# Two-layer transformer kernel: a fifth weight place and an earlier token copy in the expert layers

**Profile.** One profiled execution on the slowest core, in us unless ns is written; L12 is line 12 of the kernel. 1 busy time (PEld: TensorE's weight loads), 2 busy tenths in 40 slices (PEclk: granted clock), 3 DMA queues, 4 the chain that ended last, 5 costly groups with the idle time before them and its releaser, 6 DMA issues.

```text
span 2242.9 us, 22765 instructions
## 1 busy us (share of the span) xinstructions
PE 1988.0 (89%) x8560; PEld 1085.0 (48%) x8560; DVE 817.7 (36%) x1579; ACT 394.3 (18%) x679; POOL 137.8 (6%) x139
## 2 busy tenths in 40 slices
PE   7999998888866999999999999999988888888782
PEld 4553335544434566666567776666553333233220
DVE  3426524421215455555645454223253111111015
ACT  2335531000002222222211101111110000000000
POOL 0001010221110000000000000000002111011000
PEclk9999998899998999999999999999989999899996
DMA  8412104699966111111112223222349999999982
GB/s 229 154 33 88 56 1 151 229 419 417 417 269 208 57 47 56 56 47 34 35 49 82 66 64 122 75 75 75 131 191 359 426 426 424 426 426 425 425 368 114
DMA packets 169278, 434.73 MB, mean 194 GB/s; under 512 B 25741, under 2 KB 129933, under 8 KB 143852
## 3 DMA queue, kind: packets, MB, share of 16 engines
q1 hardware_dynamic: 158212, 417.52, 48.7%
q0 software_dynamic: 10864, 16.08, 2.1%
q10 hardware_dynamic: 120, 0.03, 0.0%
HBM read 428.44 MB, written 24.74 MB: 202 GB/s over the span
## 4 chain that ended last, share of the span: by engine, by line
PE 36%; DMA 8%; DVE 4%; issue 1%; ACT 1%; SPq 0%; ACTq 0%; POOLq 0%; POOL 0%; DVEq 0%
PE bank L1960 9%; DMA stream<-in_w 6%; PE bank L2243 5%; PE bank L1477 5%; PE bank L1490 4%; PE bank L1478 4%; PE bank L2329 2%; PE bank L2041 2%; DMA work<-in_w 2%; PE bank L2070 1%; PE bank L2059 1%; PE bank L2023 1%; PE bank L2019 1%; DVE work L1551 1%; DVE xres L2670 0%
## 5 line engine op out<-in xcount | busy, mean ns | idle before, releaser
L1477 PE MATMUL bank<-stream,work 128*64 128x256 f32 (+1 forms) x960 | 327.9, 500 | 61.6 <-DMA stream<-in_w 32.4
L1478 PE MATMUL bank<-stream,work 128*64 128x256 f32 (+1 forms) x960 | 327.9, 500 | 0.0
L1638 PE MATMUL bank<-hT,stream 128*128 128x512 f32 x512 | 230.4, 593 | 1.3 <-DVE hT L1021 1.3
L1477 PEld LDWEIGHTS bank<-stream,work 128*64 128x64 f32 x960 | 136.6, 144 | 159.9 <-issue 74.7
L1581 DVE TENSOR_TENSOR work<-bank,work 64x512 f32<-64x512 f32 (+1 forms) x70 | 39.2, 559 | 428.1 <-ACT work L1536 428.1
L1478 PEld LDWEIGHTS bank<-stream,work 128*64 128x64 f32 x960 | 136.6, 144 | 85.9 <-issue 69.6
L1490 PE MATMUL bank<-stream,work 128*64 128x512 f32 x624 | 143.0, 603 | 32.0 <-DVE work L1584 31.9
L1638 PEld LDWEIGHTS bank<-hT,stream 128*128 128x128 f32 x512 | 93.4, 190 | 99.5 <-issue 98.0
L1536 ACT ACTIVATE work<-bank 64x512 f32<-64x512 f32 (+1 forms) x70 | 34.1, 488 | 490.8 <-PE bank L1478 490.8
L1960 PE MATMUL bank<-stream 128*128 128x256 f32 x480 | 113.1, 383 | 3.3 <-ACT work L1985 3.3
L2243 PE MATMUL bank<-work,stream 128*128 128x512 f32 x256 | 112.5, 592 | 0.0
(11 more groups left out here) (407 smaller groups left out, 2775.6 us busy)
## 6 DMA issues: line engine op xcount, KB each, us to landing
stream<-in_w SPq DMA_DIRECT2D x72, 2048.0 KB, 25.3
work<-in_w SPq DMA_DIRECT2D x20, 2048.0 KB, 26.5
stream<-in_w_in SPq DMA_DIRECT2D x68, 512.0 KB, 4.2
stream<-in_w_gate SPq DMA_DIRECT2D x32, 1024.0 KB, 19.1
stream<-in_w_up SPq DMA_DIRECT2D x32, 1024.0 KB, 24.9
stream<-in_w_down SPq DMA_DIRECT2D x24, 1024.0 KB, 23.8
hT<-in_w SPq DMA_DIRECT2D x10, 2048.0 KB, 30.1
stream<-in_w_in SPq DMA_DIRECT2D x16, 1024.0 KB, 5.4
```

Source lines behind the costliest of these rows:

```text
L1477: pe.matmul(bank[2 + s][other:other + 64, 0:m.ff], tokens, m.wg[slot][:, k, :], start=k == 0, stop=k == KD - 1)
L1478: last = pe.matmul(bank[2 + s][mine:mine + 64, 0:m.ff], tokens, m.wu[slot][:, k, :], start=k == 0, stop=k == KD - 1)
L1638: last = pe.matmul(bank[4 + c % 2][:, :], w_hg[:, c, k, :], hT[:, k, :], start=k == 0, stop=k == KD - 1)
```

**Starting point.**

| what | value |
|---|---|
| time, median of 3 runs | 2241.76 us (2236.18 to 2241.89) |
| profiled execution, its own time | 2244.68 us |
| its span | 2242.9 us |
| TensorE busy (matmul) | 1988.0 us, 89% |
| VectorE busy | 817.7 us, 36% |
| ScalarE busy | 394.3 us, 18% |
| GpSimd busy | 137.8 us, 6% |
| mean granted TensorE clock | 0.955 |
| DMA | 434.73 MB, mean 194 GB/s |

**Task.**

```python
def _hier_moe(x, w_group, b_group, w_router, b_router, w1, w3, w2):
    ...
    order = jnp.argsort(eid)
    e_sorted = eid[order]
    counts = jnp.zeros((N_EXPERTS_2,), jnp.int32).at[eid].add(1)
    ...
    rows = jnp.full((n_blocks * MOE_BLOCK,), t, jnp.int32).at[dest].set(tok[order])
    ...
    x_pad = jnp.concatenate([x, jnp.zeros((1, d), x.dtype)], 0)
    xb = x_pad[rows].reshape(n_blocks, MOE_BLOCK, d)

    def expert_block(args):
        xs, e = args
        return (jax.nn.silu(xs @ w1[e]) * (xs @ w3[e])) @ w2[e]

    yb = lax.map(expert_block, (xb, block_expert))
    y = yb.reshape(-1, d) * row_w[:, None].astype(x.dtype)
    return jax.ops.segment_sum(y, rows, num_segments=t + 1)[:t]
```

**Patch.** In layer 1 a fifth place for weights is laid over buffers that are free in the stage (half of `yg`, and `hT` for the down weights), and expert 4 is loaded into it after experts 2 and 3; a routing buffer moves to `xgT` for that. The last part of the routing, the order of the experts, becomes a function `order_dve` of its own, which runs after the copy of the first pair's tokens; the numbers of the tokens of pairs 1 and 2 are worked out before it. The load of the token list waits for the order, since it lies over a buffer of it. SyncE reads each expert number just before the load that needs it, and the count of spare blocks after the main pairs. Spare pairs use other places.

```diff
-                m.place.append(places(m.yg[:, NT, 0:D // 2] if layer == 1 else m.sg))
+                m.place.append(places(m.xgT[:, 1, 0:4, :].rearrange("p k t -> p (k t)") if layer == 1 else m.sg))
...
-                slots = ((in_stream(16384), in_stream(0), in_stream(6144), (stream[:, 12288:16384], flat(m.rows))) if layer == 1 else
+                slots = ((in_stream(16384), in_stream(0), in_stream(6144), (stream[:, 12288:16384], flat(m.rows)),
+                          (flat(m.yg[:, NT:, :]), flat(hT)[:, 0:n])) if layer == 1 else
...
                 if m.layer == 1:
-                    return (2 * b, q + 1), (2 * b + 1, q + 1)
+                    return tuple((2 - 2 * b + s, q - EXPERTS // 4 + 7 + b) for s in range(2))
...
             dve.tensor_copy(m.dest_i, m.dest.rearrange("p a b -> p (a b)")).then_inc(routed, 1)
+            for q in (1, 2):
+                dve.wait_ge(*after(numbered, m.past * 3 + q))
+                step(dve.tensor_scalar(m.first_f[:, q - 1:q], bank[6 - q][:, 0:1], float(SEQ), None, ALU.add))
+            dve.tensor_copy(m.first_i, m.first_f).then_inc(first_in[0], 1)
+
+        def order_dve(dve, m):
+            def step(ins):
+                ins.then_inc(*dve_own.up())
+                dve.wait_ge(*dve_own.now())
 
             step(dve.tensor_tensor(m.cmb, m.ove.unsqueeze(1).to_broadcast([P, SPARE, EXPERTS]),
...
             dve.tensor_copy(m.blk_i, m.blk).then_inc(routed, 1)
-            for q in (1, 2):
-                dve.wait_ge(*after(numbered, m.past * 3 + q))
-                step(dve.tensor_scalar(m.first_f[:, q - 1:q], bank[6 - q][:, 0:1], float(SEQ), None, ALU.add))
-            dve.tensor_copy(m.first_i, m.first_f).then_inc(first_in[0], 1)
...
             act.wait_ge(listed, 32 * NT * (m.past + 1))
+            act.wait_ge(routed, 2 * m.past + 2)
...
-                moves = [(n, e(), slot) for n, e, slot in moves]
+                known = []
                 for n, e, slot in moves:
+                    known.append(e())
                     sp.wait_ge(m.gu_done, n)
-                    load_gate_up(sp, m, e, slot)
-                for n, e, slot in moves:
+                    load_gate_up(sp, m, known[-1], slot)
+                for (n, _, slot), e in zip(moves, known):
                     sp.wait_ge(m.d_done, n)
                     load_down(sp, m, e, slot)
 
             def listed_expert(n):
+                sp.wait_ge(routed, 2 * m.past + 2)
                 return sp.value_load(m.blk_i[0:1, bass.ds(n, 1)], min_val=0, max_val=EXPERTS - 1)
...
+            turns(body)
             need = blocks_needed(sp, m)
-            turns(body)
...
             tokens_dve(dve, m, 0, 0, 6)
+            order_dve(dve, m)
             scale_rows()
...
             for e in (2, 3):
                 load_expert(sp, moe1, e, e)
+            load_gate_up(sp, moe1, 4, 4)
+            sp.wait_ge(lg_done, 1)
+            load_down(sp, moe1, 4, 4)
```

More of the change, by code:

```diff
@@ L1135, in __init__ @@
                 m.y_out = [sem(f"y_out{i}") for i in range(2)] if layer == 1 else [y_out20, y_out21]
-                m.gu_in = ((gains_in, 112), (bias_in, 32), (w_pair_in[0], 24 * PAIRS), (w_pair_in[1], 24 * PAIRS)) if layer == 1 else [
+                m.gu_in = ((gains_in, 112), (bias_in, 32), (w_pair_in[0], 24 * PAIRS), (w_pair_in[1], 24 * PAIRS), (ident_in, 16)) if layer == 1 else [
                     (hg_in[c], 16 * G_HEADS) for c in range(3)]
-                m.down_in = [(x_in[i], 16) for i in range(NT)] if layer == 1 else [
+                m.down_in = [*((x_in[i], 16) for i in range(NT)), (gain_in, 16)] if layer == 1 else [
                     (hg_in[3], 16 * G_HEADS), (hg_in[4], 16 * G_HEADS), (ret_in[0], 16 * R_HEADS)]
@@ L1393, in further @@
                 next_spare((i - PAIRS_MAIN + ahead) * 2, [(i * 2 + s + 1, slot) for s, (slot, _) in enumerate(m.spare_slots(i, q, b))])
+            turns(body)
             need = blocks_needed(sp, m)
-            turns(body)
             for j in range(ahead):
-                next_spare(2 * j, [(2 * (PAIRS_MAIN - ahead + j) + s + 1, slot) for s, (slot, _) in enumerate(m.spare_slots(PAIRS_MAIN + j, EXPERTS // 4, j))])
+                next_spare(2 * j, [(LAST_BLOCK[max(p for p in range(EXPERTS) if p % m.n_slots == slot)] + 1, slot)
+                                   for slot, _ in m.spare_slots(PAIRS_MAIN + j, EXPERTS // 4, j)])
             spare(sp, need, further)
```

**Predicted.** The prediction took expert weight loads to bound the expert stages. It summed 7.5 + 5.6 - 4 us in layer 1 and 5.4 in layer 2, 14.5 us off 2241.8, to 2227.5 us, range 2219 to 2236.

**Outcome.** Run time stayed within half a per cent, down by 0.18%.

The changed kernel takes 2236.22 us (median of 20 runs, 2232.69 to 2243.64) against 2240.97 us before in the same comparison. The ratio is 0.9982, with a 95% interval of 0.9975 to 0.9988: 4 to 5 us faster. The profiled execution has a span of 2232.8 us. That is 10.1 us less than the one shown of before, but 4.6 us of it lie between the two expert layers, in code that the change does not touch.

A forecast was written before the change was run, and what follows sets the result against it.

The forecast's parts named there:

- the net of the earlier copy in layer 1: Start of the layer 1 expert stage: TensorE starting 5.6 us earlier, less 4 us taken off for a gap.
- That the weight stream bounds the stages, so that bytes taken out of it shorten the end: Expert stages: weight loads are the limit; loading one layer 1 expert (3.15 MB) before the stage saves 7.5 us.
- That TensorE starts 5.6 us earlier in layer 1: Layer 1 start: copying the first pair's tokens before the ordering starts TensorE and frees its first place 5.6 us earlier.
- That a gap of 4 us is all that the earlier start costs: Layer 1: next down weights still wait for the first pair, its SiLU for the unmoved token list; 4 us off.
- That layer 2 gains 5.4 us in the same way: Layer 2 start: the token copy and first reload move about 5.4 us earlier, all counted as gain.
- The other side that the prediction named: Both layers: earlier weights collide with the token list's scatter and reading, delaying the first SiLU; about 2249 us; slower 0.04.
- That cheaper expert numbers and moved places for spare blocks bring nothing: Expert number reads and spare-block places: no gain seen from either, so no term in the sum.

**Why the prediction was wrong.**

The prediction was 2227.5 us, some 14 us faster than the 2241.8 us it started from, with a range up to 2236 us. The kernel became 4 to 5 us faster, and its time of 2236.22 us lies just outside. What failed is the net of the earlier copy in layer 1.

**That the weight stream bounds the stages, so that bytes taken out of it shorten the end: held.** With the fifth weight place alone the layer 1 stage fell from 277.33 to 271.97 us. The step was over-sized: 3.15 MB at 418 GB/s make 7.5 us, and 60 us into the stage the stream was indeed 3.1 MB ahead, but only 5.4 us reached the end of the stage. Where the last 2 us went is not shown; in that kernel the DMA engines moved only 309 GB/s from 630 to 640 us and 110 GB/s from 640 to 650 us, near the end of the stage at 655 us, so that TensorE may set the tail.

**That TensorE starts 5.6 us earlier in layer 1: held, in its size.** Counted from the first routing step, the copy came 5.6 us earlier (21.29 against 26.86 us). The first reload came even 7.3 us earlier (26.34 against 33.60 us), since the hidden products that free the place for it ran at a granted clock of 1.00 (407 to 411 us), behind a wait of 1.7 us; before the change they began at 0.57 (411 to 415 us), behind a wait of 6.7 us.

**That a gap of 4 us is all that the earlier start costs, since the list of tokens is "no earlier": this is the step that failed.** It took the list's time as given and counted only what waits behind it. The list became later. The main cause of the measured outcome is that the weights, issued 7.3 us earlier, are in the DMA engines together with GpSimd's scatter of the token list and its gather of the second pair's tokens: when the last scatter was issued, the DMA engines were full at 426 GB/s (415 to 419 us), where before the change they moved 80 GB/s at that point (411 to 415 us). The list was complete 8.14 us after its last scatter was issued, against 2.15 us before; TensorE waited 8.3 us for the gathered tokens, where it had not waited; and, counted from the first routing step, the SiLU of the first pair started 6.2 us later and the next down weights, which wait for the first pair, were issued 7.0 us later. With the earlier copy alone, and no fifth place, the layer 1 stage grew from 277.33 to 281.71 us: the copy cost 4.4 us where the prediction had it bring 1.6 us (5.6 less the gap of 4). With both parts in, and only the reload held back until the list had landed, the list took 2.13 us again and the stage fell from 276.71 to 271.79 us. So in layer 1 the loss of the copy ate nearly all that the place had brought, 5.4 us.

**That layer 2 gains 5.4 us in the same way: right in direction, over-sized.** With the earlier copy in layer 2 alone the kernel took 0.9991 of the time before, some 2 us less, with an interval that touches none. There the reload came 8.4 us earlier, but the list was complete 3.5 us later and the first down weights were issued no earlier. In the first 60 us of the stage 23.6 MB were moved against 21.9 MB before, by estimate worth about 4 us at 425 GB/s. The kernel with the earlier copy in both layers and no fifth place took as long as the one before, though its layer 1 stage lost 4.4 us, which also leaves some 4 us for layer 2. So the term is 2 to 4 us, by estimate.

**The other side that the prediction named was the right mechanism.** It described this collision in one sentence, as a case that makes the kernel slower in both layers, to about 2249 us, and gave slower a chance of 0.04. The mechanism came, its price did not: layer 2 did not become slower, and the fifth place paid for layer 1. It should have been a cost in the main sum: the trace of before has both sides of it, the scatters issued from 403.97 to 415.5 us and a first reload at 416.39 us, which an advance of 5.6 us puts into the middle of them.

**That cheaper expert numbers and moved places for spare blocks bring nothing: held for the numbers in layer 1.** The kernel with the earlier copy in layer 2 alone carries the cheaper expert numbers, and its layer 1, else as before the change, took 276.99 us against 277.33 us. The moved places no run took apart; the sum of the place alone and the copy alone comes within 0.4 us of both together in layer 1.

**What to carry to other kernels.**

A bulk load that can start earlier starts into whatever the DMA engines are doing then. Before pulling it ahead, list the small transfers that are in flight at the new time and ask which engine waits for their completion; if one of them is on the path of the next bulk load, let it land first. The larger buffer ahead of the stage filled idle DMA time and met nothing: the list was complete 2.29 us after its last scatter with it, and in layer 1 it was worth 5.4 us by itself, but only 0.6 us together with the earlier start.

**What the runs showed of the hardware.**

Here small transfers took much longer to complete beside bulk loads, though they move little: in layer 1 eight scatters of 4 bytes a row were complete 2.1 to 2.3 us after the last issue where the weights were issued behind the last of them (four kernels), and 8.1 to 8.6 us where they were issued among them (two kernels). In layer 2 it was 4.7 to 4.8 us (two kernels) against 7.7 to 9.0 us (four). The Trainium skill, page "DMA: Bandwidth & Descriptors", section "Queues, rings and completion order", says that a completion's semaphore write lands only after every earlier write of that DMA engine, across its queues; no run here tells that from plain queueing of the data.

TensorE's clock followed the stall: in the changed kernel TensorE was busy 3.09 of the 10 us from 420 to 430 us and the granted clock of that stretch was 0.50, the 1.2 GHz level, so that the first down product took 6.55 us against 3.65 us at full clock. So the stall cost more than its length. The longer product does not hang on the collision alone: with the reload held back TensorE still waited 3.3 us for gathered tokens and 3.0 us for the product behind the SiLU, and the first down product took 6.09 us.

Code that is the same differed by 4.6 us between the profiled executions of the kernel before and the changed one (1003.7 against 999.1 us from the end of layer 1 to the routing of layer 2). From 1100 to 1200 us the granted clock was 0.95 in the one and 1.00 in the other; whether that makes all of it is not shown. The difference is as large as the effect of this change, and two spans alone would have doubled it.
